# The fourth key block by plain fp32 products in a fused decoder block on eight cores

## The chip, the cores and the metric

One Trainium2 chip, eight cores, one launch. The time is the device time in microseconds of the slowest core. There is no exchange between the cores: each computes 64 of the 512 positions and reads all weights for itself.

## The reference, cut to what matters

One decoder layer in float32, x of 512 x 2048:

```python
h = rmsnorm(x, g_attn);  proj = h @ w_in           # q, k, v of groups A, B, C
out_a = dilated_attention(qa, ka, va, table_a)      # 6 heads
out_b = diff_attention(qb, kb, vb, table_b, ...)    # 4 heads, two maps each
out_c = stick_breaking_attention(qc, kc, vc)        # 6 heads
x = x + concat(out_a, out_b, out_c) @ w_out
h = rmsnorm(x, g_mlp)
x = x + square(relu(h @ w_mlp_in)) @ w_mlp_out      # 2048 -> 8192 -> 2048
return rmsnorm(x, g_final)
```

## The kernel before

**Tokens.** Core c owns every eighth position, in falling order. Keys are handled in four blocks of 128. As attention is causal, block b is seen by only `SEEN[b]` = 64, 48, 32, 16 of a core's 64 queries. Block 3, the fourth, is seen by 16.

**Precision.** Products of rounded fp32 (fp32r) are used with split operands: each number is hi + lo, both fp32r, and `three` forms hi*hi, hi*lo, lo*hi. A half (128 x 1024) of a weight or of x is split by ScalarE (`parts[:, 0]`, a copy, line 527) and VectorE (`parts[:, 1]`, the difference, line 835). Some products are plain fp32 (`mm` on F32 tiles), each of which is two records of TensorE in the trace. All products but the transposes are put down to line 1153.

**Keys are never projected.** Instead of k = x W_k, the own queries are carried through W_k: `carry(r)` multiplies raw (unsplit) tiles of W_k with q, six plain products of 64 columns for a step of A or C. ScalarE (`carried_hi`, line 534) and VectorE (`carried_lo`, line 841) copy the result out of PSUM, times g, as hi and lo, into `carried` (a ring of 3). `add_scores(r)` then adds x_r^T times carried to the scores of the four key blocks: per block three fp32r products, of 384, 288, 192 and 96 columns in A and C. There are 48 such steps: r = 0 to 15 for B, 16 to 31 for A, 32 to 47 for C; s = r - 16. TensorE's order is `add_scores(r)`, `carry(r + 2)`, with softmax transposes (s = 6 to 22), `back_b`, and `a_back_to_keys` (s = 28, 29) put between by hand.

**Value phase.** 32 steps n. `weigh(n)` multiplies x (keys by features) by the probabilities of eight heads: per key block three fp32r products, of 512, 384, 256 and 128 columns. Its hi and lo parts, times g, go to `weighted` (ring of 3, lines 714 and 1018), and `project(n - 2)` multiplies them by W_v: eight products of 256 columns. Between them stand the C group's stick-breaking sums (n = 0 to 13), whose probabilities are written at n = 12 (`probs_hi`, ScalarE, line 739) and n = 13 (`probs_lo`, VectorE, line 1049) and wanted at n = 16, and the transposes and norm of the first half of the output (n = 16 to 24).

**After that** come w_out (16 units) and the MLP: 64 units each of w_up and w_down. A unit is 1 MB, loaded by SP's one queue in a fixed order (`UNITS`). There are 8 slots `raw` and 4 slots in `work` that are opened on the way. `BEFORE[u]` is the unit that u replaces; `slot_free` (line 458 on) lets SP wait until that one has been split (`s_lo`), or, for W_k, multiplied (`s_c`). SP waits in order, so what is behind a waiting load waits too. x is loaded twice, as xt (features by keys, units of 4 steps, for the scores) and xk (for the value phase).

Of the kernel before, what the change touches and what calls it, by code (L numbers as in the profile page):

```python
# [155 lines left out]
def build(nc, wqb, wqac, wk, wv, wo, w_up, w_down, x_t, x_k, x_own, x_own_t, g_attn, g_final, bias_in, smalls, out):  # L156
    ctx = ExitStack()
    with ctx:
        def sb(name, shape, dtype=F32):
            return ctx.enter_context(nc.sbuf_tensor(name, shape, dtype))  # L160

        def sem(name):
            return ctx.enter_context(nc.semaphore(name))
# [43 lines left out]
        bias_of = [bias_rows_in[:, (t + TILES - TILES_B) % TILES, :] for t in range(TILES)]  # L207
        own_sq = work[:, 3584:5632]
        q_rows = work[:, 0:2048]
        zc, tc = work[:, 7168:8128], work[:, 8128:9088]  # L210
        bias_ins = work[0:34, 7168:7168 + 14 + VEC]
        tab, onehot = bias_ins[:, 0:14], bias_ins[:, 14:14 + VEC]
# [20 lines left out]
        given = sb("small_inputs", [P, 305])  # L233
        gm, gs, keep, drop = given[:, 0:16], given[:, 16:17], given[:, 17:33], given[:, 33:49]
        lam_v = given[:, 49:305].rearrange("p (n c) -> p n c", n=4)
        small = sb("small", [P, 128])
        ga, eps_c = small[:, 0:16], small[:, 33:34]
        lam_s, lam_e, lam_col = small[:, 34:36], small[:, 36:38], small[:, 38:39]
# [67 lines left out]
        s_c = sem("carried_in_psum")  # L306
        s_ch, s_cl = sem("carried_hi_made"), sem("carried_lo_made")
        s_sc = sem("block_scores_added")
        s_kss = sem("key_sums_in_psum")
        s_kroot, s_krstd = sem("key_root"), sem("key_rstd")  # L310
        s_lamp, s_lam, s_lame, s_lamd, s_lamc = sem("lambda_products"), sem("lambda_sums"), sem("lambda_exps"), \
# [88 lines left out]
        def width(r):  # L400

            return P * HEADS_B if r < NK else MAPS * NQ
# [10 lines left out]
        def b_back(b):  # L413
            return bank[7][:, B_BACK_COL[b]:B_BACK_COL[b] + HEADS_B * SEEN[b]].rearrange("p (h q) -> p h q", h=HEADS_B)
# [31 lines left out]
        @block.sync  # L446
        def _(sp):
            sp.dma_start(ga, g_attn).then_inc(s_ga, 16)
            sp.dma_start(x_own_f, x_own_t).then_inc(s_own, 16)

            def slot_free(u):

                old = BEFORE[u]
                if old is not None:
                    kind, i = UNITS[old]
                    if kind == "wk":
                        sp.wait_ge(s_c, 4 * i + 4 if i < 4 else NK + (16 * (i - 4) + 15) // 6 + 1)
                    else:
                        sp.wait_ge(s_lo, SPLIT_OF[old])
                    if kind == "xt" and i < 4:  # L460
                        sp.wait_ge(s_xsq, 2 * i + 2)

            for u, (kind, i) in enumerate(UNITS):

                if u == EXTRA_FIRST[3]:
                    sp.wait_ge(s_kss, 1)
                if u == EXTRA_FIRST[1]:
                    sp.wait_ge(s_el, TILES_B)
                if u == EXTRA_FIRST[2]:
                    sp.wait_ge(s_pl[2], 4)  # L470
                if u == EXTRA_FIRST[0]:
                    sp.wait_ge(s_el, TILES)
                slot_free(u)
                if u == 0:

                    for part in range(2):
                        cols = slice(1024 * part, 1024 * part + 1024)
                        sp.dma_start(raw_of(0)[:, cols], wqb[0][:, cols]).then_inc(s_first[part], 16)
                    continue
                sp.dma_start(raw_of(u), SOURCE[kind][i % 4 if kind in ("xt", "xk") else i])\  # L480
                    .then_inc(s_raw[SLOT[u]], 16)
                if u == 10:
                    sp.dma_start(x_dup[:, :], x_own).then_inc(s_xdup, 16)
                if u == 24:
                    sp.dma_start(given[:, :], smalls).then_inc(s_small, 16)
            slot_free(G_FIN)
            sp.dma_start(g_fin, g_final.rearrange("(o c) -> o c", o=1).to_broadcast([NQ, D])).then_inc(s_gfin, 16)
            for n, g in enumerate((0, 2, 1, 3)):
                sp.wait_ge(s_done[n % 2], n // 2 + 1)
                sp.dma_start(out[:, 512 * g:512 * g + 512], final_rows[:, 512 * g:512 * g + 512]).then_inc(s_out, 16)  # L490
            sp.wait_ge(s_out, 64)
# [19 lines left out]
        def _(act):  # L511
# [17 lines left out]
            def carried_hi(r):  # L529

                act.wait_ge(s_c, r + 1)
                if r >= CARRIED_RING:
                    act.wait_ge(s_sc, r - CARRIED_RING + 1)
                nc.scalar.activation(carried[:, r % CARRIED_RING, 0, 0:width(r)], bank[4 + r % 2][:, 0:width(r)], ACT.Copy,  # L534
                                     scale=ga[:, r % NK:r % NK + 1]).then_inc(s_ch, 1)

# [61 lines left out]
            def b_probs_hi(b):  # L598
                act.wait_ge(s_backb, 2 * (b // 2) + 2)
                for i in range(PASSES):  # L600
                    nc.scalar.activation(probs(p_hi, i, b, (6, 0)[i], 2), b_back(b)[:, 2 * i:2 * i + 2, :], ACT.Copy,
                                         scale=key_rstd[:, b:b + 1]).then_inc(s_ph[1], 1)

            def a_probs_hi(b):
                act.wait_ge(s_backa, 1 if b in (0, 3) else 2)
                nc.scalar.activation(probs(p_hi, 0, b, 0, 6), a_back(b), ACT.Copy, scale=key_rstd[:, b:b + 1])\
                    .then_inc(s_ph[0], 1)

            for r in range(STEPS):
# [95 lines left out]
            for n in range(WEIGHS):  # L705
# [29 lines left out]
                if n == 12:  # L735
                    act.wait_ge(s_pe, 1)
                    nc.scalar.preload_act_table(ACT.Sqrt)
                    for b in range(NB):
                        nc.scalar.activation(probs(p_hi, 1, b, 2, 6), c_cols(tc, b), ACT.Copy,
                                             scale=key_rstd[:, b:b + 1]).then_inc(s_ph[2], 1)  # L740
                if n == NK + 4:
                    mixed_hi(0)
# [81 lines left out]
        def _(dve):  # L824
# [81 lines left out]
            for r in range(STEPS):  # L906
# [56 lines left out]
                if s in (12, 13, 15, 16):  # L963
                    softmax_rows_lo((12, 13, 15, 16).index(s))
                if s in (20, 23):
                    for b in ((0, 1) if s == 20 else (2, 3)):
                        b_probs_lo(b)

                if s == 17:
# [8 lines left out]
                if s in (25, 26, 28):  # L978
                    softmax_rows_lo(TILES_B + (25, 26, 28).index(s))
                if s in (30, 31):  # L980
                    for b in ((0, 3) if s == 30 else (1, 2)):
                        a_probs_lo(b)

            def add_out_halves(i):
# [31 lines left out]
            for n in range(WEIGHS):  # L1016
# [27 lines left out]
                        nc.vector.tensor_tensor(diagonal(zc, b), diagonal(zc, b), over_heads(drop), ALU.add)\  # L1044
                            .then_inc(s_ex, 1)
                if n == 13:
                    for b in range(NB):
                        dve.wait_ge(s_ph[2], b + 1)
                        nc.vector.scalar_tensor_tensor(probs(p_lo, 1, b, 2, 6), c_cols(tc, b), key_rstd[:, b:b + 1],
                                                       probs(p_hi, 1, b, 2, 6).bitcast(F32), ALU.mult, ALU.subtract)\  # L1050
                            .then_inc(s_pl[2], 1)
# [99 lines left out]
        def _(pe):  # L1151
# [77 lines left out]
            def add_scores(r):  # L1229

                pe.wait_ge(s_cl, r + 1)
                g = group_of(r)
                if r == NK:

                    pe.wait_ge(s_qr[0], 3)
                    pe.wait_ge(s_qr[1], 1)
                if r == 2 * NK:

                    pe.wait_ge(s_evb[0], 2)
                    pe.wait_ge(s_evb[1], 2)  # L1240
                x = ready("xt", r // 4, r // 2 % 2)
                own_q = [carried[:, r % CARRIED_RING, t, 0:width(r)].rearrange("p (m q) -> p m q", q=NQ) for t in range(2)]
                for b in range(NB):
                    keys = slice(SEQ * (r % 2) + P * b, SEQ * (r % 2) + P * b + P)
                    opens = r % NK == 0 and b < (3 if g == "b" else 2)
                    last = three(score_psum(g, b), [x[:, t, keys] for t in range(2)], [q[:, :, 0:SEEN[b]] for q in own_q],
                                 opens)
                last.then_inc(s_sc, 1)
# [56 lines left out]
            for r in range(STEPS):  # L1305
# [33 lines left out]
                    pe.wait_ge(s_el, TILES)  # L1339
                    a_back_to_keys((0, 3))  # L1340
                if s == 29:
                    pe.wait_ge(s_pl[1], 8)
                    a_back_to_keys((1, 2))
                add_scores(r)
                if r + 2 < STEPS:
# [2 lines left out]
            def weigh(n):  # L1348

                i, fb = divmod(n, NK)  # L1350
                x = ready("xk", 4 * i + fb // 4, fb // 2 % 2)
                if n == 0:
                    pe.wait_ge(s_pl[0], 4)
                    pe.wait_ge(s_pl[1], 8)
                if n == 2:
                    pe.wait_ge(s_z, 4)
                if n == NK:
                    pe.wait_ge(s_pl[2], 4)
                if n >= Y_RING:
                    pe.wait_ge(s_yl, n - Y_RING + 1)  # L1360
                o = by_query(bank[Y_BANK[n % Y_RING]][:, :])
                for b in range(NB):
                    block_cols = slice(512 * (fb % 2) + P * b, 512 * (fb % 2) + P * b + P)
                    last = three(o[:, :, 0:SEEN[b]], [x[:, t, block_cols] for t in range(2)],
                                 [probs(t, i, b, 0, PASS_HEADS) for t in (p_hi, p_lo)], b == 0)
                last.then_inc(s_y, 1)
# [222 lines left out]
```

## Time and profile before

| | us |
|---|---|
| median of 2 runs | 780.49 (771.96 and 789.01) |
| the profiled execution | 770.45 |
| its span on the slowest core, 3 | 768.7 |
| spans of the eight cores | 754.3 to 768.7 |
| TensorE busy, core 3 | 655.5 (85%) |
| VectorE, ScalarE busy | 584.4, 516.4 |
| DMA | 227.70 MB, 296 GB/s mean |

A span runs from the first to the last instruction of a core. "Busy" of TensorE counts its pipelined records, whose ends are modelled; start-to-start distances in a timeline are the firmer measure of what a product costs. The chain that ended last is followed back from the last instruction, each piece ending where the next was released. By it the end is set for 40% of the span by DMA, 39% TensorE, 12% VectorE, 6% ScalarE.

### The profile page before, as it was taken

How to read it: one execution, taken by the hardware profiler on the slowest of the kernel's cores; microseconds unless marked ns; L12 is line 12 of the kernel's file. 1: busy time of each engine (PE TensorE's matmuls, PEld its weight loads, DVE VectorE, ACT ScalarE, POOL GpSimd, SP SyncE). 2: the span in 40 equal slices, each digit the busy share in tenths (PEclk: the TensorE clock that was granted, in tenths of full speed). 3: DMA queues.
4: the chain of work that ended last, by engine and by line, in shares of the span. 5: the costliest groups of instructions: out<-in, count | busy, mean ns of one | idle time of the engine just before them, and what ended most of it. 6: DMA issues, size and time to landing. Idle time of an engine off the chain costs nothing.

```text
span 768.7 us, 9051 instructions; the slowest of 8 cores (754.3 to 768.7 us)
## 1 busy us (share of the span) xinstructions
PE 655.5 (85%) x3362; PEld 506.4 (66%) x3362; DVE 584.4 (76%) x645; ACT 516.4 (67%) x640; POOL 4.9 (1%) x13
## 2 busy tenths in 40 slices
PE   4898899999999999969778999877777777777775
PEld 2687789999999989946556666544444454454442
DVE  3586754766738898879798999877777887778775
ACT  4676544555548787668677999766776666767664
POOL 0000010000000000000000000000000000000000
PEclk9899999999869999999899999999999999999998
DMA  8999699867865777889989999999999999999981
GB/s 264 336 339 328 222 260 327 308 209 222 275 227 183 240 261 290 284 272 297 353 286 326 342 338 345 332 331 340 341 343 324 347 339 334 341 341 334 323 311 32
DMA packets 32683, 227.70 MB, mean 296 GB/s; under 512 B 3728, under 2 KB 3856, under 8 KB 5440
## 3 DMA queue, kind: packets, MB, share of 16 engines
q1 hardware_dynamic: 31648, 225.10, 87.0%
q10 hardware_dynamic: 992, 2.03, 1.2%
q8 instruction: 27, 0.44, 0.2%
q14 instruction: 16, 0.13, 0.1%
HBM read 226.53 MB, written 0.58 MB: 295 GB/s over the span
## 4 chain that ended last, share of the span: by engine, by line
DMA 40%; PE 39%; DVE 12%; ACT 6%; issue 2%; SPq 1%; ACTq 0%; DVEq 0%
PE bank L1153 39%; DMA raw<-w_down 17%; DMA raw<-w_up 9%; DMA work<-w_down 9%; DVE w_parts L835 8%; ACT w_parts L527 3%; DMA raw<-wqac 3%; DMA raw<-wqb 2%; ACT x_parts L527 1%; DVE work L856 1%; DVE work L1097 0%; DVE x_parts L835 0%; PE bank L1253 0%; ACT work L562 0%; DVE carried_ring L1018 0%
## 5 line engine op out<-in xcount | busy, mean ns | idle before, releaser
L835 DVE TENSOR_TENSOR w_parts<-raw,w_parts 128x1024 fp32r<-128x1024 f32 x250 | 296.5, 1220 | 60.0 <-ACT w_parts L527 59.3
L527 ACT ACTIVATE w_parts<-raw 128x1024 fp32r<-128x1024 f32 x250 | 253.8, 1053 | 75.0 <-DMA raw<-w_down 28.0
L1153 PE MATMUL bank<-w_parts,own_stationary 128*128 128x512 f32 x768 | 225.6, 430 | 52.7 <-DVE w_parts L835 52.3
L1153 PEld LDWEIGHTS bank<-w_parts,own_stationary 128*128 128x128 f32 x768 | 138.2, 197 | 133.0 <-DVE w_parts L835 104.6
L1153 PE MATMUL bank<-w_parts,hidden 128*128 128x512 f32 x512 | 147.1, 421 | 33.8 <-DVE w_parts L835 30.4
L1153 PEld LDWEIGHTS bank<-w_parts,hidden 128*128 128x128 f32 x512 | 89.4, 191 | 86.7 <-DVE w_parts L835 72.3
L835 DVE TENSOR_TENSOR w_parts<-work,w_parts 128x1024 fp32r<-128x1024 f32 x102 | 120.6, 1220 | 22.9 <-ACT w_parts L527 22.3
L527 ACT ACTIVATE w_parts<-work 128x1024 fp32r<-128x1024 f32 x102 | 103.7, 1053 | 33.1 <-DMA work<-w_down 16.3
L1153 PE MATMUL bank<-carried_ring,x_parts 128*128 128x384 f32 (+6 forms) x576 | 95.8, 319 | 0.6 <-issue 0.6
L1153 PEld LDWEIGHTS bank<-carried_ring,x_parts 128*128 128x128 f32 x576 | 90.7, 203 | 4.4 <-issue 0.9
L534 ACT ACTIVATE carried_ring<-bank,small 128x384 fp32r<-128x384 f32 (+1 forms) x48 | 29.7, 619 | 76.8 <-PE bank L1153 76.7
L841 DVE SCALAR_TENSOR_TENSOR carried_ring<-bank,small,carried_ring 128x384 fp32r<-128x384 f32 (+1 forms) x48 | 31.6, 659 | 53.9 <-ACT carried_ring L534 53.7
L1153 PE MATMUL bank<-probs_hi,x_parts 128*128 128x512 f32 (+3 forms) x256 | 62.4, 317 | 2.2 <-issue 1.1
L1153 PEld LDWEIGHTS bank<-probs_hi,x_parts 128*128 128x128 f32 x256 | 45.5, 189 | 5.4 <-issue 1.3
L1153 PE MATMUL bank<-q_of_a_and_c,raw 128*128 128x64 f32 x352 | 47.0, 286 | 0.0
L835 DVE TENSOR_TENSOR x_parts<-raw,x_parts 128x1024 fp32r<-128x1024 f32 x30 | 36.7, 1223 | 10.4 <-ACT x_parts L527 10.1
L1153 PEld LDWEIGHTS bank<-q_of_a_and_c,raw 128*128 128x128 f32 x352 | 44.2, 202 | 0.0
L1153 PE MATMUL bank<-probs_lo,x_parts 128*128 128x512 f32 (+3 forms) x128 | 41.3, 323 | 0.0
L1153 PE MATMUL bank<-w_parts,carried_ring 128*128 128x256 f32 x256 | 36.8, 287 | 0.7 <-DVE work L991 0.7
L714 ACT ACTIVATE carried_ring<-bank,small 128x512 fp32r<-128x512 f32 x32 | 22.0, 689 | 16.6 <-PE bank L1153 16.6
L1153 PEld LDWEIGHTS bank<-w_parts,carried_ring 128*128 128x128 f32 x256 | 32.3, 189 | 0.9 <-issue 0.9
L1018 DVE SCALAR_TENSOR_TENSOR carried_ring<-bank,small,carried_ring 128x512 fp32r<-128x512 f32 x32 | 23.9, 748 | 10.8 <-ACT carried_ring L714 10.8
(157 smaller groups left out, 409.5 us busy)
## 6 DMA issues: line engine op xcount, KB each, us to landing
raw<-w_up SPq DMA_DIRECT2D x43, 1024.0 KB, 33.2
raw<-w_down SPq DMA_DIRECT2D x42, 1024.0 KB, 32.6
work<-w_down SPq DMA_DIRECT2D x22, 1024.0 KB, 32.6
work<-w_up SPq DMA_DIRECT2D x21, 1024.0 KB, 33.0
raw<-wk SPq DMA_DIRECT2D x15, 1024.0 KB, 14.6
raw<-wv SPq DMA_DIRECT2D x13, 1024.0 KB, 6.4
raw<-wqac SPq DMA_DIRECT2D x12, 1024.0 KB, 16.3
raw<-wo SPq DMA_DIRECT2D x11, 1024.0 KB, 7.5
```

Source lines behind the costliest of these rows:

```text
L527: nc.scalar.activation(parts[:, 0, :], raw_half(half), ACT.Copy).then_inc(s_hi, 1)
L534: nc.scalar.activation(carried[:, r % CARRIED_RING, 0, 0:width(r)], bank[4 + r % 2][:, 0:width(r)], ACT.Copy, scale=ga[:, r % NK:r % NK + ...
L714: nc.scalar.activation(weighted[:, n % Y_RING, :, 0, :], by_query(bank[Y_BANK[n % Y_RING]][:, :]), ACT.Copy, scale=ga[:, n % NK:n % NK + 1 ...
L835: nc.vector.tensor_tensor(parts[:, 1, :], src, parts[:, 0, :].bitcast(F32), ALU.subtract)\
L841: nc.vector.scalar_tensor_tensor(lo, bank[4 + r % 2][:, 0:width(r)], ga[:, r % NK:r % NK + 1], hi.bitcast(F32), ALU.mult, ALU.subtract).th ...
L856: nc.vector.tensor_tensor(sq_sum, sq_sum, sq_new, ALU.add).then_inc(s_sqsum, 1)
L1018: nc.vector.scalar_tensor_tensor(weighted[:, n % Y_RING, :, 1, :], by_query(bank[Y_BANK[n % Y_RING]][:, :]), ga[:, n % NK:n % NK + 1], wei ...
L1153: return nc.tensor.matmul(o, a, b, start=start, stop=True, skip_group_check=True)
```

## The change

For key block 3, three places change.

- `add_scores` of A and C (r >= 16): instead of three fp32r products of 96 columns there is one plain fp32 product, of the raw xt tile and a new unsplit copy of the carried values, `carried_last`. ScalarE makes that copy (128 x 96) in `carried_hi`, ahead of the hi part. A new semaphore `s_c3` says that it is made.
- `weigh`: instead of three fp32r products of 128 columns one plain product of the raw xk tile and `probs_last`, to which ScalarE now writes block 3's probabilities (instead of to `p_hi`). VectorE's four kinds of low part for block 3 go, five instructions in all: two of B, one of A, one of C, as B writes two per block.
- As the raw tiles are now read by TensorE, SP releases an xt slot (i >= 4) after its last score product and an xk slot after its last weighing.

The B sweep, carry and project stay. `probs_last` lies over the lambda inputs, `carried_last` over the part of `work` that later holds the C logits.

```diff
+        carried_last = work[:, 7168:7456].rearrange("p (s m q) -> p s m q", s=CARRIED_RING, m=MAPS)
+        probs_last = given[:, 49:305].rearrange("p (i h q) -> p i h q", i=PASSES, h=PASS_HEADS)
+        s_c3 = sem("carried_for_last_block_copied")
@@ slot_free
+                    if kind == "xt" and i >= 4:
+                        sp.wait_ge(s_sc, 4 * i + 4)
+                    if kind == "xk":
+                        sp.wait_ge(s_y, 4 * i + 4)
@@ sync
                 if u == EXTRA_FIRST[2]:
-                    sp.wait_ge(s_pl[2], 4)
+                    sp.wait_ge(s_pl[2], 3)
+                    sp.wait_ge(s_ph[2], 4)
@@ carried_hi
+                if r >= NK:
+                    nc.scalar.activation(carried_last[:, r % CARRIED_RING, :, :],
+                                         bank[4 + r % 2][:, 0:width(r)].rearrange("p (m q) -> p m q", q=NQ)[:, :, 0:SEEN[3]],
+                                         ACT.Copy, scale=ga[:, r % NK:r % NK + 1]).then_inc(s_c3, 1)
@@ b_probs_hi, a_probs_hi, C probabilities: the target alone
-                nc.scalar.activation(probs(p_hi, 0, b, 0, 6), a_back(b), ACT.Copy, scale=key_rstd[:, b:b + 1])\
+                nc.scalar.activation(probs(p_hi, 0, b, 0, 6) if b < 3 else probs_last[:, 0, 0:6, :], a_back(b), ACT.Copy, scale=key_rstd[:, b:b + 1])\
@@ vector: no low parts for block 3
-                    for b in ((0, 1) if s == 20 else (2, 3)):
+                    for b in ((0, 1) if s == 20 else (2,)):
-                    for b in ((0, 3) if s == 30 else (1, 2)):
+                    for b in ((0,) if s == 30 else (1, 2)):
-                    for b in range(NB):
+                    for b in range(3):
                         dve.wait_ge(s_ph[2], b + 1)
@@ add_scores
+                    if b == 3 and r >= NK:
+                        pe.wait_ge(s_c3, r - NK + 1)
+                        last = mm(score_psum(g, b), raw_half(("xt", r // 4, r // 2 % 2))[:, keys],
+                                  carried_last[:, r % CARRIED_RING, :, :], False)
+                        continue
@@ before s = 29, n = 0 and n = NK: one block less of s_pl, s_ph instead
-                    pe.wait_ge(s_pl[0], 4)
-                    pe.wait_ge(s_pl[1], 8)
+                    pe.wait_ge(s_pl[0], 3)
+                    pe.wait_ge(s_ph[0], 4)
+                    pe.wait_ge(s_pl[1], 6)
+                    pe.wait_ge(s_ph[1], 8)
@@ weigh
+                    if b == 3:
+                        last = mm(o[:, :, 0:SEEN[b]], raw_half(("xk", 4 * i + fb // 4, fb // 2 % 2))[:, block_cols],
+                                  probs_last[:, i, :, :], False)
+                        continue
```

## Rows read from the trace of the kernel before

**Rows 1.** The chain that ended last, core 3: start us, us, what

```profile
102.54 31.57 PE bank L1153 x248
...
230.46 21.58 PE bank L1153 x150
...
268.15 1.14 ACT probs_hi L739 x3
...
273.21 1.52 DVE probs_lo L1049 x4
...
295.09 30.93 PE bank L1153 x218
...
473.49 29.97 DMA raw<-w_down
```

**Rows 2.** The page's 40 slices of 19.2 us: granted clock (tenths), GB/s

```profile
PEclk9899999999869999999899999999999999999998
...
GB/s 264 336 339 328 222 260 327 308 209 222 275 227 183 240 261 290 284 272 297 353 286 326 342 338 345 332 331 340 341 343 324 347 339 334 341 341 334 323 311 32
```

**Rows 3.** The chain that ended last, core 2, 200 to 480 us

```profile
204.35 11.92 PE bank L1153 x96
...
221.87 21.57 PE bank L1153 x150
```

**Rows 4.** Spans and granted clock of the cores

```profile
core 2: 754.3 us, clock 0.981
core 3: 768.7 us, clock 0.966
...
core 5: 763.5 us, clock 0.971
...
core 7: 759.5 us, clock 0.978
```

**Rows 5.** TensorE's timeline, core 3, A sweep: start us, us, what

```profile
161.86 1.77 PE L1153 MATMUL bank<-carried_ring,x_parts 128*128 128x384 f32 x12
163.46 1.51 PE L1153 MATMUL bank<-q_of_a_and_c,raw 128*128 128x64 f32 x12
164.79 1.76 PE L1153 MATMUL bank<-carried_ring,x_parts 128*128 128x384 f32 x12
```

**Rows 6.** TensorE's timeline, core 2, inside the transposes at s = 29

```profile
208.88 0.27 PE L1153 MATMUL bank<-ident_r,own_stationary 128*128 128x96 f32 x1
208.99 0.28 PE L1153 MATMUL bank<-ident_r,hidden 128*128 128x96 f32 x1
```

**Rows 7.** TensorE's timeline, core 3, value phase

```profile
308.55 0.27 PE L1153 MATMUL bank<-probs_hi,x_parts 128*128 128x128 f32 x1
308.66 1.16 PE L1153 MATMUL bank<-w_parts,carried_ring 128*128 128x256 f32 x8
...
311.51 1.16 PE L1153 MATMUL bank<-w_parts,carried_ring 128*128 128x256 f32 x8
```

**Rows 8.** TensorE's timeline, core 3: plain products of 128 and of 512 columns

```profile
105.42 1.10 PE L1153 MATMUL bank<-q_of_b,raw 128*128 128x128 f32 x8
...
760.12 1.93 PE L1153 MATMUL bank<-x_own_rows,halves 128*64 128x512 f32 x4
```

**Rows 9.** TensorE's timeline, core 3, the stall at s = 28

```profile
205.59 0.33 PE L1153 MATMUL bank<-ident_r,own_stationary 128*128 128x128 f32 x1 [0.61 <-DVE softplus_and_softmax_lo L889]
```

**Rows 10.** Groups by line and form: a small PSUM copy of ScalarE; VectorE's split

```profile
L835 DVE TENSOR_TENSOR w_parts<-raw,w_parts 128x1024 fp32r<-128x1024 f32 x250 | 296.5, 1220 | 60.0 <-ACT w_parts L527 59.3
...
L601 ACT ACTIVATE probs_hi<-bank,small 128x96 fp32r<-128x96 f32 x2 | 0.6, 356 | 0.0
```

**Rows 11.** SP's timeline, core 3: when loads of w_out are issued

```profile
314.64 0.33 SPq L480 DMA_DIRECT2D work<-wo  x1
...
320.83 6.04 SPq L480 DMA_DIRECT2D work<-wo  x2
```

**Rows 12.** Stage windows, core 3: busy of each engine (x), clock, DMA share, GB/s

```profile
387.00:403.00 16.00, 14.26 (x56) 10.61 (x56) 15.58 (x15) 14.21 (x18) 0.00 (x0) 0.89 0.85 269
```

More of the change, by code:

```diff
@@ L600, in b_probs_hi @@
                 for i in range(PASSES):
-                    nc.scalar.activation(probs(p_hi, i, b, (6, 0)[i], 2), b_back(b)[:, 2 * i:2 * i + 2, :], ACT.Copy,
-                                         scale=key_rstd[:, b:b + 1]).then_inc(s_ph[1], 1)
+                    first = (6, 0)[i]
+                    nc.scalar.activation(probs(p_hi, i, b, first, 2) if b < 3 else probs_last[:, i, first:first + 2, :],
+                                         b_back(b)[:, 2 * i:2 * i + 2, :],
+                                         ACT.Copy, scale=key_rstd[:, b:b + 1]).then_inc(s_ph[1], 1)
             def a_probs_hi(b):
                 act.wait_ge(s_backa, 1 if b in (0, 3) else 2)
-                nc.scalar.activation(probs(p_hi, 0, b, 0, 6), a_back(b), ACT.Copy, scale=key_rstd[:, b:b + 1])\
+                nc.scalar.activation(probs(p_hi, 0, b, 0, 6) if b < 3 else probs_last[:, 0, 0:6, :], a_back(b), ACT.Copy, scale=key_rstd[:, b:b + 1])\
                     .then_inc(s_ph[0], 1)
@@ L738, in _ @@
                     for b in range(NB):
-                        nc.scalar.activation(probs(p_hi, 1, b, 2, 6), c_cols(tc, b), ACT.Copy,
+                        nc.scalar.activation(probs(p_hi, 1, b, 2, 6) if b < 3 else probs_last[:, 1, 2:8, :],
+                                             c_cols(tc, b), ACT.Copy,
                                              scale=key_rstd[:, b:b + 1]).then_inc(s_ph[2], 1)
@@ L1352, in weigh @@
                 if n == 0:
-                    pe.wait_ge(s_pl[0], 4)
-                    pe.wait_ge(s_pl[1], 8)
+                    pe.wait_ge(s_pl[0], 3)
+                    pe.wait_ge(s_ph[0], 4)
+                    pe.wait_ge(s_pl[1], 6)
+                    pe.wait_ge(s_ph[1], 8)
                 if n == 2:
@@ L1357, in weigh @@
                 if n == NK:
-                    pe.wait_ge(s_pl[2], 4)
+                    pe.wait_ge(s_pl[2], 3)
+                    pe.wait_ge(s_ph[2], 4)
                 if n >= Y_RING:
```

## The prediction

> **What bounds the kernel now.** I read the chain of waits first, because it says which resource sets the end in each stretch; then the stage windows, then the engine timelines of one step of each stage, then the queue of DMA issues and the table of cores.
>
> The chain has three parts. From 102 to about 325 us it is TensorE, with a few hand-overs: one piece runs 102.54 to 134.11 without a break, others 230.46 to 252, 295.09 to 326 [rows 1]. Between 268.15 and 283 it is ScalarE and VectorE, which make the C probabilities and have fallen behind their splits [rows 1]. From 326 to 473 it is the DVE/ACT splitting of w_out and of the first MLP weights with TensorE between. From 473.49 on it is DMA of w_down and w_up [rows 1]. The change works in the first part only, so the first question is whether time won there reaches the end. DMA moves 183 to 290 GB/s in the 19 us slices from 154 to 345 us and 311 to 347 after 403 [rows 2]: early on the queue waits for slots, later it is full. Its position in the late stream is set by when the slots came free, so an earlier TensorE moves the whole stream. The cores show it: core 2 reached product n = 2 of the value phase at 221.87, core 3 at 230.46, 8.6 us later, with the same order of work [rows 1, 3]; they end at 754.3 and 768.7, and between core 7 (759.5, no late arrival) and core 3 there are 9.2 us [rows 4]. Core 5, as late as core 3, ends at 763.5, so the cores' own spread is some 5 us, but the shift arrives about one for one.
>
> **What a product costs.** A step of the A sweep at full clock takes 2.93 us (161.86 to 164.79): 1.60 us for twelve score products, 1.33 us for the twelve records of six plain fp32 products, 64 columns each [rows 5]. So a plain product is two records, 0.111 us each, though it has only 64 columns. A rounded (fp32r) product of 96 columns starts 0.11 us after the one before [rows 6], one of 128 columns likewise (308.55 to 308.66) [rows 7]. Small products thus cost about 0.11 us a record, whatever their columns. For plain products of 128 columns, eight records took 1.10 us with the last one's tail; the tail of the 64-column group is 1.51 - 1.33 = 0.18, so (1.10 - 0.18) / 8 = 0.115 a record [rows 5, 8]. The change replaces three rounded records of 96 columns (0.33 us) by two plain ones (between 0.222 at 64 and 0.23 at 128 columns), and in the value phase three of 128 (0.33) by two (0.23). Saving: 0.10 to 0.12 us in either; I take 0.11. That is 1/26 of a step, not the two products that the diff seems to drop.
>
> The Trainium skill, FP8 and Floating Point Precision, section TensorE Precision Notes, says that true FP32 takes four passes through the array. By that alone three 96-column rounded products would be 288 column passes against 384, and the change would lose: this speaks against it. The trace agrees for wide products (plain, 512 columns: two records of some 0.45 us each make a product, where 512 columns passed once at 2.4 GHz are 0.21), but not in what it would charge here, since the rows at 64 to 128 columns sit on the floor of 0.11 us per record [rows 5, 7, 8]. It is a rival below.
>
> **Part by part.**
> 1. *A and C sweeps*, steps r = 16 to 47. Steps 16 to 42 (27) lie on a pure TensorE chain: 27 x 0.11 = 3.0 us. Step 43 lies ahead of a stall: at s = 28 TensorE waits 0.61 us for the last softmax tile's low part, which VectorE makes behind a split behind the carried copy of step 44 [rows 9]. What step 43 saves is waited away there: 0.
> 2. *The added ScalarE copy* (128 x 96 from PSUM, once a step, ahead of the one to `carried`). The nearest row is a 128x96 copy from PSUM of 0.36 us [rows 10]. In an ordinary step it hides: carried values of step r are wanted a full step (2.8 us) after their products end, and copy 0.36, high part 0.58 and low part 0.62 fit. At s = 28 they don't: the copy stands in the chain that TensorE waits for: -0.3 us (0.26 to 0.36, as neighbours overlap by 0.1).
> 3. Steps 44 to 47. On core 3 TensorE runs at the lower level (1.2 GHz) for much of 192 to 230 us (the slice digits 8 and 6) [rows 2], where a record costs twice as much, so 4 x 0.2 = 0.8 us (0.4 at the full clock).
>  Sweeps: 3.0 - 0.3 + 0.8 = 3.5 us.
> 4. *Value phase*, n = 0 to 31, period 2.86 us (308.66 to 311.51 for one) [rows 7]. TensorE sets the time in about 24: n = 0, seven of 2 to 9, 10 to 13, 19 and 20, and 22 to 31 (the 31 us piece from 295.09 [rows 1]). 24 x 0.11 = 2.6 us. The others stand ahead of waits for ScalarE or VectorE (x split at n = 2, the C exponents at 9, the C probabilities 14 to 18, the first out half at 21) and give nothing.
> 5. *VectorE* drops its low part for block 3: two small ones at s = 23, one at s = 30, one at n = 13. Only the last is on the path: four took 1.52 us from 273.21 [rows 1], the smallest some 0.3. 0.3 us.
>  Value phase: 2.9 us. *Waits*: `s_c3` adds one wait to each scoring step on TensorE. No row prices a satisfied wait. 2.93 us less 24 records at 0.111 (wide ones more: 0.16 for 384 columns, 0.12 for 288) leaves under 0.1 us for two of them; so 0 to 0.05 x 32 = 1.5 us. I take 0, since the copy lands a step early. The waits on `s_pl` and `s_ph` ask for what was finished anyway.
> 6. *SP queue*. A slot with xt (i >= 4) or xk is now released after its last product, not its last split, and everything behind in SP's order waits too: wk, wv, wo. In the sweeps the hold is two to three steps (up to 9 us), while a wk or xt unit is used 20 us and more later. The last xk counts most: wo 9 (the second wo issue into `work` there), issued at 314.64, must now wait for the end of n = 31, about 323, and with it wo 10 and wo 11 (the latter issued at 320.83 before) [rows 7, 11]. (n = 26 ends at 308.66 and five periods of 2.86 follow.) Three MB in one burst take 9 us at 340 GB/s and land by 332. The first half of wo 9 is half 18 of w_out, some 16 splits of 1.2 us behind the end of n = 31 [rows 10], near 342: no consumer waits. The stream is then up to 3 us late when it fills up at about 348, but it has a gap: in 387 to 403 its share is 0.85, which is 2.4 us idle [rows 12]. So 0 to 0.6 us, 3 if the gap doesn't take it. I take 0.
>
> **Sum.** 3.5 + 2.9 = 6.4 us: span 768.7 - 6.4 = 762.3. The profiled execution is 770.45, 1.75 above its span: 764.1. The two runs shown are 771.96 and 789.01 (median 780.49): the same saving gives 765.6 by the lower and 774.1 by the median. As a median of few runs lies somewhat above a profiled one, I forecast 766; the likeliest case's own range is 761 to 770.
>
> **Rivals.**
> - *The half-speed stretch goes away.* Cores 3 and 5 have it, core 2 doesn't (204.35 to 221.87 is 17.5 us for what takes core 3 from 205.59 to 230.46, 24.9) [rows 1, 3, 9]. It begins just behind the stall at s = 28, and the change shifts both. Without it the slowest would be like core 7: 759.5 - 6.0 + 1.75 = 755. For: core 7's mean clock of 0.978 against 0.966 says that it lacks the stretch too. Against: the stall grows, from 0.6 to about 1.0 us. 0.13.
> - *Slower: a second half-speed stretch.* If TensorE falls to 1.2 GHz once more on the slowest core for as long as now, it costs 7.4 us again: 764.1 + 7.4 = 771.5, just above before; in the value phase with its longer stalls, up to 776. It decides from 6.4 us on. For: every wait that TensorE meets in the value phase grows by what it saves ahead. Against: the clock's digit stays at 9 from 230 to 365 us now, with the C chain's waits in it [rows 1, 2]. 0.10.
> - *Products by their columns* (the skill's four passes): a record of 128 plain columns would take 0.21 to 0.24 and a product 0.45 (a quarter of 1.93 x 2 at 512 would be 0.24) [rows 8]; at the upper price each replacement costs 0.1 instead of saving it: 764.1 + 12.8 = 777. The row at 105.42 contradicts this nearly outright. 0.03.
> - *DMA holds swallow it*: the burst behind n = 31, or one earlier, leaves the stream 3 to 6 us late: 767 to 770. 0.14.
> - The change doing nothing on the path: excluded by the pure TensorE chain.
> - The forecast: 0.60.
>
> **Range and chances.** The cases reach from 755 to 777, and a median may carry some disturbance as the second run shown does: 755 to 779, leaving out the columns rival's tail and the lowest end of the first rival. 2% is about what a measurement of this kernel can tell from no change, 15 us here. Only the first rival reaches it, and not always: faster 0.12. Slower by 15 us needs two mishaps: 0.04. Within: 0.84.
>
> **What would show it.** Step period of the A sweep 2.82 instead of 2.93; value phase period 2.75 instead of 2.86; the two plain records of block 3 0.11 to 0.12 us apart; the wait at s = 28 about 0.4 us longer; start of n = 2 some 3.5 us and end of n = 31 some 6 us earlier on a core with the same clock; wo 9 to 11 issued together at the end of n = 31, and no wait of a split for wo. Wrong if the block 3 records are 0.17 us or more apart, if the C chain or the splits hold the period at 2.86, or if DMA-bound time begins no earlier than 473.

## The result, and the profile after

Before 772.32 us (median of 42 runs), after 767.55 us (median of 43). The ratio of comparable runs is 0.9944, 95% interval 0.9925 to 0.9963, so 4.3 us faster (2.9 to 5.8), clear of chance but within the 2%. I had forecast 766 us with a saving of 6.4. In some runs, before and after alike, two or four cores of a die have a lower clock for a long part of the run; such runs are left out of every ratio.

I read the change by three stages: from the first A score product to the transposes at s = 28, from there to the first weighing product, and from there to the first w_out product. In the kernel before and in the changed one the first and the third repeat from core to core within 0.05 us, and the second too, on cores whose clock doesn't fall in it. These are the four starts on TensorE's timeline, first of the kernel before on core 2:

```profile
114.24 1.77 PE L1153 MATMUL bank<-carried_ring,x_parts 128*128 128x384 f32 x12
...
204.35 0.33 PE L1153 MATMUL bank<-ident_r,own_stationary 128*128 128x128 f32 x1 [0.60 <-DVE softplus_and_softmax_lo L889]
...
216.77 0.47 PE L1153 MATMUL bank<-probs_hi,x_parts 128*128 128x512 f32 x1 [0.50 <-issue]
...
317.28 2.02 PE L1153 MATMUL bank<-w_parts,own_stationary 128*128 128x512 f32 x8
```

and of the changed kernel on core 3:

```profile
113.64 1.48 PE L1169 MATMUL bank<-carried_ring,x_parts 128*128 128x384 f32 x9
...
201.69 0.33 PE L1169 MATMUL bank<-ident_r,own_stationary 128*128 128x128 f32 x1 [0.95 <-DVE softplus_and_softmax_lo L905]
...
214.14 0.47 PE L1169 MATMUL bank<-probs_hi,x_parts 128*128 128x512 f32 x1 [0.63 <-issue]
...
312.67 2.02 PE L1169 MATMUL bank<-w_parts,own_stationary 128*128 128x512 f32 x8
```

The differences of the starts are the stages: 90.11, 12.42 and 100.51 us before, 88.05, 12.45 and 98.53 after. In all 203.04 against 199.03, a saving of 4.0 us, within the 2.9 to 5.8 that the ratio shows at the end. The wait at s = 28 (the number in brackets) has grown from 0.60 to 0.95 us, as forecast.

Where in the value phase the 2.0 us arise is seen in the chain that ended last of the changed kernel, core 3, in the same columns as [rows 1]:

```profile
172.43 0.58 ACT carried_ring L547
173.01 0.99 ACT probs_hi L615 x4
174.02 1.07 DVE probs_lo L911 x4
175.14 1.06 PE bank L1169 x8
...
219.17 11.30 PE bank L1169 x76
...
232.64 1.23 DVE x_parts L851
233.86 1.14 DVE w_parts L851
235.00 1.08 DVE softplus_and_softmax_lo L1051
236.12 4.33 PE bank L1169 x29
...
261.46 1.28 DVE probs_lo L1065 x3
...
282.91 29.94 PE bank L1169 x208
...
463.85 30.08 DMA raw<-w_down
```

The last long piece, ten value steps, took 30.93 us before [rows 1] and takes 29.94: 0.10 us a step, what two records instead of three should give. But from n = 2 to the start of that piece it was 295.09 - 230.46 = 64.63 us before [rows 1] and is 282.91 - 219.17 = 63.74: only 0.89 us for twenty steps. Compared start by start (core 2 before, core 3 after), each ordinary step saves 0.10 us, and parts of that are given back at four places: 0.18 us before n = 2, 0.42 in step 7, 0.22 before n = 16, 0.30 before n = 19; steps 9 and 21 save nothing. The piece that ran 21.58 us without a break [rows 1] is now cut in two by VectorE, which finishes its splits and the low part of the softplus (L1051) at 236.1, when TensorE has already come to the cumulative sums at n = 7. And in the sweep a chain that wasn't there before stands at 172.43 to 175.14: ScalarE's carried high part behind the added copy, four high parts of B's probabilities, four low parts, and TensorE behind them at s = 20.

The page's slices, to be held against [rows 2]:

```profile
PEclk9999999999999999899689999999999999999997
...
GB/s 261 332 335 325 293 262 319 265 233 238 302 234 166 263 252 291 297 332 333 308 304 333 336 344 339 325 337 338 339 335 339 337 336 337 333 340 337 336 244 31
```

On this core the clock doesn't fall at 207 us this time. But it falls at 317.7, behind the 1.65 us wait for the split of w_out (the 8 in slice 17, a slice that had a 9 before). The same 24 products take 6.33 us instead of 4.07 there; the first line is the kernel before, the others are the change, all core 3. The last is a window: its ends and length, TensorE's busy time, granted clock, DMA share, GB/s:

```profile
329.51 4.07 PE bank L1153 x24
...
316.34 6.33 PE bank L1169 x24
...
317.00:325.00 8.00, 8.00 (x30) 0.57 0.97 284
```

Such a fall within 15 us of the first w_out product stands on 5 of 8 cores here, on none of 8 in the kernel before. The DMA-bound part begins at 463.85 instead of 473.49 us, most of it because this core had the 1.2 GHz stretch at 207 us before and hasn't now; its rate is as before.

### The profile page after: what moved, and what is told of

Same layout as the page of the kernel before. It is cut to its first block, busy times and chain, and to the rows that moved or that the text cites. A ratio compares the mean times of both kernels' runs of the same rounds, so it can differ in the third digit from the quotient of the medians.

```text
span 762.8 us, 8971 instructions; the slowest of 8 cores (753.9 to 762.8 us)
## 1 busy us (share of the span) xinstructions
PE 647.7 (85%) x3298; PEld 496.2 (65%) x3298; DVE 583.1 (76%) x641; ACT 523.5 (69%) x672; POOL 4.9 (1%) x13
## 4 chain that ended last, share of the span: by engine, by line
DMA 40%; PE 36%; DVE 13%; ACT 7%; issue 2%; SPq 1%; ACTq 0%; DVEq 0%
PE bank L1169 36%; DMA raw<-w_down 18%; DMA raw<-w_up 9%; DMA work<-w_down 9%; DVE w_parts L851 8%; ACT w_parts L535 4%; DMA raw<-wqac 3%; DMA raw<-wqb 2%; ACT x_parts L535 1%; DVE work L872 1%; DVE x_parts L851 1%; ACT work L575 1%; DVE work L1113 0%; PE bank L1275 0%; ACT carried_ring L547 0%
## 5 line engine op out<-in xcount | busy, mean ns | idle before, releaser
L1169 PE MATMUL bank<-w_parts,own_stationary 128*128 128x512 f32 x768 | 230.7, 440 | 52.9 <-DVE w_parts L851 52.9
L1169 PEld LDWEIGHTS bank<-w_parts,own_stationary 128*128 128x128 f32 x768 | 143.3, 203 | 133.2 <-DVE w_parts L851 104.4
L1169 PE MATMUL bank<-carried_ring,x_parts 128*128 128x384 f32 (+4 forms) x480 | 80.2, 313 | 1.5 <-DVE carried_ring L857 1.5
L1169 PEld LDWEIGHTS bank<-carried_ring,x_parts 128*128 128x128 f32 x480 | 73.7, 189 | 4.9 <-issue 1.6
L1169 PE MATMUL bank<-probs_hi,x_parts 128*128 128x512 f32 (+2 forms) x192 | 53.5, 340 | 3.2 <-issue 2.0
L1169 PE MATMUL bank<-q_of_a_and_c,raw 128*128 128x64 f32 x352 | 43.5, 273 | 0.0
L1169 PEld LDWEIGHTS bank<-q_of_a_and_c,raw 128*128 128x128 f32 x352 | 41.7, 192 | 0.0
L544 ACT ACTIVATE work<-bank,small 128x96 f32<-128x96 f32 x32 | 11.0, 343 | 42.9 <-PE bank L1169 42.7
L1169 PEld LDWEIGHTS bank<-probs_hi,x_parts 128*128 128x128 f32 x192 | 35.8, 188 | 6.5 <-DVE x_parts L851 2.1
L1169 PE MATMUL bank<-probs_lo,x_parts 128*128 128x512 f32 (+2 forms) x96 | 32.4, 337 | 0.0
```

Source lines behind the costliest of these rows:

```text
L544: nc.scalar.activation(carried_last[:, r % CARRIED_RING, :, :], bank[4 + r % 2][:, 0:width(r)].rearrange("p (m q) -> p m q", q=NQ)[:, :, 0 ...
L1169: return nc.tensor.matmul(o, a, b, start=start, stop=True, skip_group_check=True)
```

## The experiments

Theory: a replaced product saves TensorE 0.10 to 0.11 us wherever TensorE sets the time; a good part is waited away, since the hand-overs from ScalarE and VectorE had less slack than I had given them, and the added ScalarE copy lengthens some. Rivals: SP's holds, the price of the plain product or its wait, or the half-clock stretch decide.

The table gives, for cores at full clock, the three stages, their sum against 203.04, and beside it what arrived at the end: the mean span of all cores whose mean clock was above 0.955 in any run, less the same mean of the kernel before on the same chip (± one standard error, counting each core as one reading; no_weigh3 and copy_only have two runs, plain_two one, so theirs says little). The last column tells on how many of such cores of the profiled execution the second stage was more than 0.4 us above its full-clock value, because TensorE ran at 1.2 GHz for a stretch behind s = 28. Core 3 of the kernel before has such a stretch, here a window of it, with the granted clock 0.50 of 2.4 GHz:

```profile
210.00:222.00 12.00, 12.00 (x53) 0.50 0.74 232
```

| kernel | stages, us | sum | end, us | stretch |
|---|---|---|---|---|
| before | 90.11, 12.43, 100.5 | 0 | | 3 of 8 |
| the change | 88.05, 12.45, 98.5 | -4.0 | ratio 0.9944 | 2 of 8 |
| change_again | 88.04, 12.44, 98.5 | -4.0 | -3.7 ± 0.6 | 5 of 8 |
| sweep_only | 88.04, 12.45, 100.5 | -2.1 | -2.9 ± 0.9 | 5 of 8 |
| value_only | 90.11, 12.43, 98.5 | -2.0 | -0.9 ± 0.7 | 4 of 8 |
| holds_only | 90.11, 12.43, 100.5 | 0.0 | +0.8 ± 0.8 | 4 of 6 |
| copy_only | 90.66, (19.8), 100.5 | +0.55 | +4.6 ± 1.4 | 6 of 6 |
| twice | 93.5, 12.89, 102.7 | +6.0 | +6.0 ± 0.7 | 5 of 6 |
| no_weigh3 | 88.04, (14.0), 94.7 to 95.0 | | -3.4 ± 1.4 | 8 of 8 |
| plain_two | 87.98, 12.49, 98.5 | -4.1 | -3.4 ± 1.4 | 5 of 8 |
| late_copy | 87.38, 12.22, 98.5 | -4.9 | -4.5 ± 0.7 | 5 of 8 |
| narrow | 87.38, 11.72, 96.8 | -7.2 | -7.4 ± 1.0 | 3 of 4 |
| narrow_early | 86.47, 11.72, 96.8 | -8.1 | -9.4 ± 0.6 | 0 of 4 |
| narrow_early_again | 86.47, 11.72, 96.8 | -8.1 | -9.8 ± 0.7 | 0 of 8 |

In brackets: no core at full clock in that stage.

copy_only's +4.6 doesn't fit its +0.55. Its six cores all have the stretch, which makes the second stage 19.8 us instead of 12.4, against three of eight before; with that counted in, some +5 would be due (an estimate from these stage lengths). The stretch passes on like everything else: over the 98 such cores of all 14 profiled executions, a core whose first w_out product starts 1 us later than that of its fellows in the same execution ends 0.93 ± 0.09 us later.

**sweep_only**: `weigh`, the probabilities and the xk hold as before.

> The kernel before with the change in the A and C sweeps alone (score products of block 3, the ScalarE copy, the xt holds). Stages on a core at full clock were 90.11 us (first A score product to the transposes at s = 28), 12.44 us (from there to the first weighing product) and 100.49 us (to the first w_out product) before, and 88.05, 12.45 and 98.50 with the whole change. Theory (each replaced product saves TensorE 0.11 us, and waits for ScalarE and VectorE take part of it back): 88.05, 12.45, 100.49, and the end about 2.0 us earlier, ratio 0.997. Rival (the SP holds or the stretch at half clock decide the end, not the stages): the stages as said, but a ratio of 1.000 or more.

**value_only**: `add_scores`, `carried_hi` and the xt hold as before.

> The change in the value phase alone (weighing products of block 3, the probabilities unsplit, the xk holds; no extra ScalarE copy in the sweeps). Theory: stages 90.1, 12.4 and 98.5 us; the first might be 0.3 less, as a block's low parts are no longer made at s = 23 and 30. End 2.0 us earlier, ratio 0.9975. Rival (the xk holds make the DMA stream late): stage 98.5, but ratio 1.000 and a DMA-bound part that begins no earlier.

The halves add up: the sweeps give 2.1 us in the first stage, the value phase 2.0 us in the third, nothing anywhere else. value_only's first stage is not 0.3 shorter, so B's and A's dropped low parts were covered. The ratio of value_only, 0.9992 (0.994 to 1.0044), holds 0.9975 and 1.000 alike; for sweep_only there is no ratio. By the core means the two have the right sign, no more.

**holds_only**:

```diff
                     else:
                         sp.wait_ge(s_lo, SPLIT_OF[old])
+                    if kind == "xt" and i >= 4:
+                        sp.wait_ge(s_sc, 4 * i + 4)
+                    if kind == "xk":
+                        sp.wait_ge(s_y, 4 * i + 4)
```

> The kernel before with nothing but the two new waits of SP, so xt and xk slots are released late; no product changes. Theory (no consumer waits, and the gap in the DMA stream before 403 us takes the lateness): stages 90.1, 12.4, 100.5, ratio 1.000 within 0.3%. Rival (holds swallow part of the gain): the same stages, but 1.5 to 3 us longer at the end, ratio 1.002 to 1.004.

SP's timeline of holds_only, core 0, shows the bursts behind n = 27 and n = 31, the second of wo 9 to 12. Before, wo 9 and wo 11 were issued 6.2 us apart [rows 11], here 0.8:

```profile
305.43 0.33 SPq L484 DMA_DIRECT2D work<-wo  x1
305.81 1.11 SPq L484 DMA_DIRECT2D raw<-wo  x2
316.85 0.33 SPq L484 DMA_DIRECT2D work<-wo  x1
317.22 0.43 SPq L484 DMA_DIRECT2D raw<-wo  x1
317.69 2.85 SPq L484 DMA_DIRECT2D work<-wo  x2
```

No stage is changed by 0.05 us: no consumer waits for a held load. At the end +0.8 ± 0.8 us: this leaves 0 and the rival's 1.5 open, and excludes little; that the stream isn't late at all is not shown. That the stage savings of the whole change arrive in full (below) speaks for 0.

**copy_only**:

```diff
 act.wait_ge(s_sc, r - CARRIED_RING + 1)
+                if r >= NK:
+                    nc.scalar.activation(carried_last[:, r % CARRIED_RING, :, :],
...
+                                         ACT.Copy, scale=ga[:, r % NK:r % NK + 1]).then_inc(s_c3, 1)
```

> The kernel before with nothing but the added ScalarE copy ahead of the carried high part, in each A and C step; nobody reads it. Theory (it lengthens the chain that TensorE waits for at s = 28 by its 0.34 us, and makes a wait at s = 20): first stage 90.6 us (90.4 to 90.8) instead of 90.11, the second up to 0.3 longer than 12.44 on a core at full clock, the third 100.5. Rival (the copy is hidden everywhere and late_copy gained by something else): 90.1 and 12.4.

**late_copy**: the same copy stands at the end of the step's ScalarE work and waits for `s_cl` of its own step, so that ScalarE and VectorE never read one PSUM bank at once; TensorE's wait on `s_c3` then also keeps the bank from being overwritten.

```diff
                         a_probs_hi(b)
+                if r >= NK:
+                    act.wait_ge(s_cl, r + 1)
+                    nc.scalar.activation(carried_last[:, r % CARRIED_RING, :, :],
...
+                                         ACT.Copy, scale=ga[:, r % NK:r % NK + 1]).then_inc(s_c3, 1)
```

> The whole change, but the ScalarE copy for block 3 is made at the end of a step's ScalarE work, not ahead of the carried high part. Theory (the copy's place lengthens the chains that TensorE waits for at s = 20, 22, 28 and 31): first stage 87.3 us instead of 88.05, second 12.2 instead of 12.45, third 98.50; some 1 us faster than the change, ratio 0.993 to before. Rival (the missing gain lies in the price of the plain products or of the added TensorE wait): 88.05 and 12.45 as before.

The copy alone, added to the kernel before, costs 0.55 us of the first stage: 0.24 up to s = 20, 0.1 up to s = 22 and 0.24 up to s = 28. Placed late in the change it gives back 0.67 in the first stage and 0.23 in the second. Both numbers were forecast to 0.1. So the prediction's "in an ordinary step it hides" was wrong at s = 20 and 22, and it stands in the chain at s = 28. The wait there is 0.85 us in copy_only (core 3) and goes from 0.95 to 0.71 in late_copy (core 2), in this order:

```profile
205.54 0.33 PE L1160 MATMUL bank<-ident_r,own_stationary 128*128 128x128 f32 x1 [0.85 <-DVE softplus_and_softmax_lo L896]
...
202.63 0.33 PE L1169 MATMUL bank<-ident_r,own_stationary 128*128 128x128 f32 x1 [0.71 <-DVE softplus_and_softmax_lo L905]
```

ScalarE's timeline of the change, core 3, shows the order at s = 20: the copy (0.34 us, next start 0.24 later), the high part, then B's high parts. `back_b(2)` on TensorE waits for the low parts that VectorE makes from these, so all that stands ahead on ScalarE is in its chain:

```profile
172.19 0.34 ACT L544 ACTIVATE work<-bank,small 128x96 f32<-128x96 f32 x1 [2.36 <-PE bank L1169]
172.43 0.58 ACT L547 ACTIVATE carried_ring<-bank,small 128x384 fp32r<-128x384 f32 x1
172.90 1.09 ACT L615 ACTIVATE probs_hi<-bank,small 128x128 fp32r<-128x128 f32 x4
```

late_copy's ratio, 0.9855 (0.967 to 1.004), is too wide to tell it from the change.

**twice**: block 3's plain product is issued two times, in `add_scores` and in `weigh`.

> The whole change, but each plain product of block 3 is issued twice, in the sweeps and in the value phase (so block 3 counts double: the output is not the reference's). Theory (such a product costs 0.22 to 0.23 us of TensorE, waits absorb some of it, and what is left arrives at the end one for one): first stage 93.6 us instead of 88.05 (28 steps of 0.22, less what the waits at s = 20, 22, 28 absorb), third 104.5 instead of 98.5, about 12 us longer than the change, ratio to before 1.010. Rival (the DMA-bound end hides what the early stages do): the stages as said, ratio below 1.003. Rival (the plain product is dearer, by its columns, 0.16 to 0.21 us a record): first stage above 96.

TensorE's timeline of the change (core 0) and of twice (core 0), one A step each:

```profile
159.83 0.38 PE L1169 MATMUL bank<-work,raw 128*128 128x96 f32 x2
160.05 1.48 PE L1169 MATMUL bank<-q_of_a_and_c,raw 128*128 128x64 f32 x12
161.33 1.49 PE L1169 MATMUL bank<-carried_ring,x_parts 128*128 128x384 f32 x9
162.66 0.38 PE L1169 MATMUL bank<-work,raw 128*128 128x96 f32 x2
```

```profile
161.12 0.60 PE L1169 MATMUL bank<-work,raw 128*128 128x96 f32 x4
161.56 1.48 PE L1169 MATMUL bank<-q_of_a_and_c,raw 128*128 128x64 f32 x12
162.84 1.48 PE L1169 MATMUL bank<-carried_ring,x_parts 128*128 128x384 f32 x9
164.16 0.60 PE L1169 MATMUL bank<-work,raw 128*128 128x96 f32 x4
```

From one block 3 to the next it is 2.83 us (162.66 - 159.83) in the change and 3.04 in twice; the plain product takes 0.22 us (160.05 - 159.83), two of them 0.44. The price of the product is settled, and the rival of dearer records falls. The first stage came out at 93.5 for 93.6 expected. The third did not: 102.7 instead of 104.5. Of 32 x 0.22 = 7.0 us only 4.2 appear, as in 19 steps, where the expectation had 27 and the prediction 24. The ratio to before is 1.0062 (1.0017 to 1.0106), where 1.010 was expected; the stages say 6.0 / 769 = 0.8%. The ratio alone would leave the rival's 1.003 open, but the core means, +6.0 ± 0.7 us, don't: what the early stages lose arrives at the DMA-bound end one for one.

**no_weigh3**: `if b == 3: continue` in `weigh`.

> The whole change, but block 3 is left out of the value phase (no product: the output is not the reference's). It takes 0.22 us of TensorE out of each of 32 steps, 7.2 us. Theory (ScalarE and VectorE, which split x and W_v and make the C probabilities, already set the time in the stretches n = 2 to 9 and 14 to 18): only some 3.5 us arrive, third stage 95.0 instead of 98.5. Rival (TensorE sets the whole value phase): 91.3.

94.7 to 95.0 us: of the 7.0 us taken out 3.5 to 3.8 arrive. So the next 0.22 us a step are worth 16 or 17 steps. The change's 0.10 was worth 20 (2.0 / 0.10), or 17 or 18 if the 0.24 us of the dropped low part are counted apart. TensorE alone doesn't set the value phase. The wait before n = 16 grows to 2.26 us, and on three cores, those with 95.0, TensorE then runs at 1.2 GHz for 3 us.

**plain_two**: `b >= 2` instead of `b == 3` in the sweeps, the copy with `SEEN[2]` columns.

> The whole change, and in the A and C sweeps block 2 (192 columns) is scored by a plain product as well; the ScalarE copy is twice as wide. Theory (a record costs the larger of 0.11 us and its two passes by column, 0.16 us at 192): two records 0.32 us in place of three of 0.11, so the A step stays at 2.81 to 2.83 us, first stage 88.0 to 88.4. Rival (small records cost 0.11 us whatever their columns, as the prediction said of 64 to 128): step 2.71, first stage about 85.3.

TensorE's timeline of plain_two, core 0:

```profile
160.64 0.68 PE L1169 MATMUL bank<-work,raw 128*128 128x192 f32 x4
161.16 1.48 PE L1169 MATMUL bank<-q_of_a_and_c,raw 128*128 128x64 f32 x12
162.45 1.17 PE L1169 MATMUL bank<-carried_ring,x_parts 128*128 128x384 f32 x6
163.45 0.68 PE L1169 MATMUL bank<-work,raw 128*128 128x192 f32 x4
```

Four records, two of 192 and two of 96 columns, take 0.52 us (161.16 - 160.64); less 0.22 for block 3 leaves 0.30 for the 192-column product, 0.15 a record, where three rounded ones took 0.33. The step is 2.81 us (163.45 - 160.64), 0.02 less than the change's. The advantage is nearly used up at 192 columns. At 128 columns a product still costs 0.22 us, which is what each step of no_weigh3 is shorter by, so the columns begin to count between 128 and 192.

**narrow**: late_copy, and in `split` of both engines, for xk and for xt from unit 4, 768 of 1024 columns:

```diff
+        def no_last_block(half):
+            return half[0] == "xk" or half[0] == "xt" and half[1] >= 4
+        def by_keys(t):
+            return t.rearrange("p (f k) -> p f k", f=2)[:, :, 0:3 * P]
@@ split, ScalarE; VectorE's difference likewise
+                    if no_last_block(half):
+                        nc.scalar.activation(by_keys(parts[:, 0, :]), by_keys(raw_half(half)), ACT.Copy).then_inc(s_hi, 1)
```

> late_copy, and the splits of xt (from unit 4) and xk leave out block 3's keys, which no product reads any more in split form: 768 columns instead of 1024 on ScalarE and VectorE. Theory (the missing gain of the value phase is waited away behind the splits): about 0.27 us less on VectorE for each of 16 xk splits; the waits at n = 2 and in the C chain shorten, third stage 97.3 us instead of 98.5, the first stays at 87.4. Rival (the waits are for TensorE's own hand-overs): third stage 98.4 or more.

The third stage falls to 96.8 us, half a microsecond below what I had expected, and the second by 0.5, with not one product less on TensorE. VectorE's split of x is 0.96 us instead of 1.22. Timelines of TensorE and VectorE, narrow, core 7:

```profile
213.47 0.47 PE L1180 MATMUL bank<-probs_hi,x_parts 128*128 128x512 f32 x1
...
217.00 0.96 DVE L863 TENSOR_TENSOR x_parts<-raw,x_parts 128x768 fp32r<-128x768 f32 x1
...
218.02 0.50 PE L1180 MATMUL bank<-probs_hi,x_parts 128*128 128x512 f32 x1 [0.71 <-DVE x_parts L863]
...
310.24 2.02 PE L1180 MATMUL bank<-w_parts,own_stationary 128*128 128x512 f32 x8
```

Against late_copy the third stage gains at the four places where the change had given back, and nowhere else: 0.48 us before n = 2, 0.42 in step 7, 0.56 before n = 16, 0.29 before n = 19. So the missing gain was waited away behind the splits. In step 7 and before n = 19 narrow returns just what was lost; at n = 2 and 16 it also shortens waits that the kernel before had (1.07 and 1.13 us), so not all of its gain is the change's missing one. The change's own by-product, that block 3 of x need not be split, is worth more than half of what its products save.

**narrow_early**:

```diff
-WV_SPLIT_AT = (22, 24, 26, 28)
+WV_SPLIT_AT = (18, 22, 24, 26)
```

> narrow, and the W_v split that stands at s = 28, in the chain to the last softmax tile, is taken at s = 18 instead (the four at 18, 22, 24, 26). Theory: TensorE's wait at s = 28 (0.7 us in narrow) goes, first stage 86.7 us instead of 87.39, the others 11.7 and 96.8; in all 195.2 us on a core at full clock against 203.04 before, 7.8 us less, ratio 0.990. Rival (the DMA-bound end takes part of it, as the stream can't start earlier): stages as said, ratio above 0.994.

> narrow_early once more, as only one of its eight runs was fit to be compared: stages 86.47, 11.72 and 96.78 us on a core at full clock (8.1 us less than before), ratio to before 0.989 (0.986 to 0.992) if what the stages save reaches the end one for one; above 0.994 if the DMA-bound end takes part of it.

TensorE's timeline of narrow_early_again, core 2: no wait at s = 28 any more, 0.16 us before n = 0 and 0.72 before n = 2.

```profile
200.35 0.31 PE L1180 MATMUL bank<-ident_r,own_stationary 128*128 128x128 f32 x1
...
212.07 0.47 PE L1180 MATMUL bank<-probs_hi,x_parts 128*128 128x512 f32 x1 [0.16 <-issue]
...
216.62 0.50 PE L1180 MATMUL bank<-probs_hi,x_parts 128*128 128x512 f32 x1 [0.72 <-DVE x_parts L863]
```

The stages save 8.1 us. The ratio is 0.9846 (0.9814 to 0.9879), a gain of 11.8 us (9.3 to 14.2), below the 0.986 that I had as the lowest; the stages alone give 0.9895, outside the interval. What comes on top, 1.2 to 6.1 us, fits the half-clock stretch: in the last column it stands on 0 of 12 cores of this kernel, and on 55 of 86 of all the others, among them 3 of 4 of narrow, which differs only in where that one split stands. The cores' spans agree, all eight within 746.7 to 754.8 us:

```profile
core 1: 754.8 us, clock 0.975
core 2: 747.0 us, clock 0.985
...
core 4: 746.7 us, clock 0.985
```

**change_again**:

> The change itself, beside narrow_early on the same chip. Stages 88.05, 12.45 and 98.50 us, ratio 0.9944 as measured (0.990 to 0.999 here); narrow_early 3.8 us faster than this.

Ratio 0.9972 (0.9905 to 1.0039), too wide to add to the 43 runs; the stages repeat to 0.02 us. narrow_early is 5.7 us below it by the core means (752.1 against 757.8), more than the 3.8 expected; the stretch, on 5 of 8 cores here and on none there, can account for the rest.

## Why the prediction was right or wrong

The time, 767.55 us, lies within 755 to 779 and near 766, and a small gain within 2% was the likeliest case. The gain was over-forecast by half: 6.4 us against 4.3, and 4.0 by the stages. The 1.9 us that I put on the profiled time to get a median were about right (772.32 against the profiled 770.45 before), so the 1.5 us by which the time was missed come from the over-forecast gain.

- *One for one to the end*: right. Eight changed kernels whose stages differ by -7.2 to +6.0 us moved their end by the same within 1.7 standard errors. copy_only and narrow_early lie further off, to the side on which their cores have more or less of the stretch. The start of the DMA-bound part moved too, as told above.
- *The price, 0.11 us a replaced product*: near, 0.10. A step is 2.82 to 2.83 us instead of 2.93 [rows 5], ten value steps 29.94 instead of 30.93. The rival of records priced by their columns, 0.21 to 0.24 us at 128, falls: without a product of two such records a step of no_weigh3 is 0.22 us shorter. The four passes of the Trainium skill (FP8 and Floating Point Precision, TensorE Precision Notes) give, as an estimate at one column a cycle of 2.4 GHz, 0.16 us a record at 192 columns and 0.08 at 96. The traces agree at 192 (0.15) and not at 96, where a record takes 0.11.
- *Part 1, 27 steps of a pure TensorE chain*: the step that failed first. The first stage gave 2.06 us, not 3.0 - 0.3 = 2.7. Each step saved 0.10 to 0.11, but 0.33 us were given back at s = 20, 0.21 at s = 22 and 0.33 at s = 28. The chain before had no visible wait at s = 20, but its slack there was smaller than the copy and the saving together. "In an ordinary step it hides" (part 2) was checked for the carried values alone, not for what stands behind the carried copy on ScalarE: B's probabilities, which TensorE wants within the same step. The copy's term was -0.3; it measured -0.55 in the first stage alone (copy_only), and -0.90 in the first two stages of the change (late_copy).
- *Part 3, 0.8 us in steps 44 to 47*: missed. The second stage is 12.42 before and 12.45 after; the saving meets the waits for the carried low part of step 47 and for A's probabilities at n = 0. On the stretched cores it was worth 0.4 (19.77 to 19.36).
- *Part 4, 24 value steps*: over-counted; 17 or 18. I had listed stretches in which the chain of before names TensorE. That says who was last, not by how much: at n = 7 VectorE had less slack than the 0.5 us that five faster steps save, and took over (235.00 to 236.12 in the chain above).
- *Part 5, the dropped low part at n = 13*: right, 1.52 to 1.28 us. (The instructions dropped are four, two of B, one of A, one of C, and not five.)
- *Waits on `s_c3`*: right at about 0. A step saves 0.10 of the 0.11 us that the records alone give, so 0.01 is left for the wait and all else.
- *Part 6, holds, and the rival that they swallow the gain*: bursts as described, no consumer late. At the end open between -0.8 and +2.4 us (two standard errors).
- *Rival, the stretch goes away*: it didn't with the change, 7 of 16 cores in the change and change_again. My reason against it, that the stall grows, doesn't decide: how many cores have it doesn't follow the length of the wait. With a wait of 0.60 us it stands on 11 of 22 cores, with 0.94 on 20 of 32 (0.71 to 0.73: 13 of 18; 0.84: 6 of 6; 1.04: 5 of 8). Nor was the price right: in the profiled execution of the change the slowest core, 3, is without the stretch and ends at 762.8, not near 755, as the cores differ by some 2.5 us for other reasons. narrow_early shows that the mechanism is real and that without the wait the stretch is gone.
- *Rival, a second half-speed stretch*: partly true. It didn't come in the value phase of the change but behind it, at 317 us, on 5 of 8 cores (2 of 8 in change_again, 19 of 98 in all), and took 2.3 us on core 3. By the 98 cores it makes the first product of w_down start 1.7 ± 0.2 us later and the end 1.3 ± 0.8, not the 7.4 of the prediction. Why the change has it more often was not tried.

## What to carry to other kernels

When a chain names one engine for 100 us, ask how far behind the second one is at each hand-over before multiplying a per-step saving by the number of steps; the step count that survives is what an experiment such as issuing the product twice measures. Put an added copy behind what the critical engine waits for, not ahead. And when operands are no longer used in split form, stop splitting them: that was worth 2.2 us here, the products 4.0.

## What the runs showed of the hardware

- Matrix products in a row, each with a stationary operand of its own, start 0.11 us apart at 2.4 GHz, for 16 to 128 columns, rounded or plain; a plain one counts twice. Single starts come closer (0.08 us, from 205.07 to 205.15 on core 2 before, at 32 columns). At 192 columns a plain record takes 0.15 us.
- TensorE ran at 1.2 GHz for 3 to 17 us behind a single wait of 0.6 to 1.0 us in the middle of dense work, on 55 of 86 cores; with that wait removed, on 0 of 12. On the same cores a wait of 0.7 to 1.4 us before n = 2 was never followed by one. What makes the one place different was not tried.
